# The rows of V of a head pair written by GpSimd in slot 7 in place of 3, and stored from slot 9 in place of 5

### Which function is being tuned?

```
proj = h @ w_qkvf                          # q, k, v, forget logits; 16 heads of 64
logf = log_sigmoid(f + b_f);  cum = cumsum(logf)
s = q.k / 8 + cum_q - cum_k, masked;  p = softmax(s);  o = p.v
x += o @ w_o;  x += (silu(h @ w_g) * (h @ w_u)) @ w_out
```

### What was edited?

POOL's call of `v_rows(i)` moves from slot 3 to slot 7, and ACT's call of `store_values(i)` from slot 5, after `total(i, 5)`, to slot 9, between `high_turned(i, 4)` and `normalise(i, 3)`. Every wait stays as it was, and SP's program is the same.

```
                     b, r = phase(i, n)
-                    if n == 3:
+                    if n == 7:
                         v_rows(i)
...
                 exponentials(i, 5)
                 high_turned(i, 0)
                 total(i, 5)
-                store_values(i)
                 sample(5)
...
                 exponentials(i, 9)
                 output_halves(i, 3)
                 high_turned(i, 4)
+                store_values(i)
                 normalise(i, 3)
                 sample(9)
```

### What does the profiler show before the change?

The page is one execution under the profiler, slowest core; times in us unless marked ns, Lnnn a source line. Parts: engine busy times, 40 slices in busy tenths (PEclk is TensorE's granted clock), DMA queues, the critical chain, the costliest instruction groups (busy, mean ns, idle before and its releaser), DMA issues.

```text
span 2801.2 us, 44064 instructions
## 1 busy us (share of the span) xinstructions
PE 2676.4 (96%) x17524; PEld 2474.0 (88%) x17524; DVE 1044.1 (37%) x1221; ACT 891.2 (32%) x1557; POOL 1104.1 (39%) x488
## 2 busy tenths in 40 slices
PE   6898999999779999999999999999999999999997
PEld 4666666666579999999999999999999999999997
DVE  4665666666542321221221333443232122122223
ACT  4366655666732321111111231111232111111123
POOL 2765666765224332332332452222433233233334
PEclk9999999999899999999999999999999999999999
DMA  8666777777551111111111121111111111211112
GB/s 275 213 228 237 238 273 265 243 248 239 175 202 45 45 43 55 45 41 49 42 48 53 32 59 46 45 45 46 45 45 38 53 45 38 60 42 41 53 34 80
DMA packets 279581, 290.64 MB, mean 104 GB/s; under 512 B 12915, under 2 KB 238292, under 8 KB 279334
## 3 DMA queue, kind: packets, MB, share of 16 engines
q1 hardware_dynamic: 256898, 271.17, 30.3%
q10 hardware_dynamic: 22420, 16.82, 1.9%
q0 software_dynamic: 144, 1.05, 0.1%
HBM read 267.76 MB, written 21.28 MB: 103 GB/s over the span
## 4 chain that ended last, share of the span: by engine, by line
PE 81%; DMA 5%; POOL 5%; DVE 3%; ACT 3%; issue 2%; SPq 1%; ACTq 0%; DVEq 0%; POOLq 0%
PE PS L1298 70%; POOL kpage L698 3%; PE PS L1517 2%; DMA kpage<-in_cache_k 2%; PE PS L1519 2%; PE PS L1518 2%; PE PS L1456 1%; DMA vpage<-in_cache_v 1%; PE PS L1420 1%; ACT probs L942 1%; PE PS L1479 1%; POOL w_lo L688 1%; DMA out<-raw 1%; DVE nmax L1899 1%; DVE s_raw L1855 1%
## 5 line engine op out<-in xcount | busy, mean ns | idle before, releaser
L671 POOL TENSOR_TENSOR w_lo<-raw,w_hi 128x1024 fp32r<-128x1024 f32 x192 | 463.2, 2412 | 1204.0 <-ACT w_hi L849 1204.0
L849 ACT ACTIVATE w_hi<-raw 128x1024 fp32r<-128x1024 f32 x192 | 203.8, 1061 | 1253.7 <-PE PS L1298 1242.8
L1298 PE MATMUL PS<-a_hi,w_hi 128*128 128x344 f32 x2688 | 570.5, 321 | 1.1 <-ACT rinv L880 1.1
L1298 PE MATMUL PS<-a_lo,w_hi 128*128 128x344 f32 x2688 | 570.3, 320 | 0.0
L1298 PE MATMUL PS<-a_hi,w_lo 128*128 128x344 f32 x2688 | 567.5, 319 | 0.0
L1761 DVE SCALAR_TENSOR_TENSOR t<-PS,rinv 128x1032 f32<-128x1032 f32 x112 | 138.1, 1233 | 876.0 <-PE PS L1298 874.5
L1298 PEld LDWEIGHTS PS<-a_lo,w_hi 128*128 128x128 f32 x2688 | 455.0, 189 | 0.0
L1298 PEld LDWEIGHTS PS<-a_hi,w_hi 128*128 128x128 f32 x2688 | 452.2, 188 | 1.3 <-ACT rinv L880 1.3
L1298 PEld LDWEIGHTS PS<-a_hi,w_lo 128*128 128x128 f32 x2688 | 447.8, 188 | 0.0
L698 POOL TENSOR_TENSOR kpage<-kpage,q_bc 128x1024 f32<-128x1024 f32 x128 | 304.9, 2397 | 126.2 <-DMA kpage<-in_cache_k 95.6
L1298 PE MATMUL PS<-b_hi,w_hi 128*128 128x344 f32 x1440 | 307.8, 322 | 11.0 <-DVE b_lo L2130 10.9
(11 more groups left out here) (249 smaller groups left out, 2894.8 us busy)
## 6 DMA issues: line engine op xcount, KB each, us to landing
kpage<-in_cache_k SPq DMA_DIRECT2D x128, 512.0 KB, 4.5
vpage<-in_cache_v SPq DMA_DIRECT2D x128, 512.0 KB, 5.1
raw<-in_w_ffn_in SPq DMA_DIRECT2D x88, 512.0 KB, 3.8
raw<-in_attn_w_qkvf SPq DMA_DIRECT2D x24, 512.0 KB, 5.0
vpage<-in_attn_w_qkvf SPq DMA_DIRECT2D x24, 512.0 KB, 5.3
raw<-in_w_ffn_out SPq DMA_DIRECT2D x32, 384.0 KB, 3.4
raw<-in_conv_w_in SPq DMA_DIRECT2D x24, 512.0 KB, 3.8
raw<-in_w_ffn_out SPq DMA_DIRECT2D x32, 320.0 KB, 3.1
```

Of the source, the lines that this page charges most:

```text
L671: gp.tensor_tensor(w_lo[s][:, 0:kts, 0:cols], raw[s][:, 0:kts, 0:cols], w_hi[s][:, 0:kts, 0:cols].bitcast(F32), ALU.subtract).then_inc(w_l ...
L849: act.activation(w_hi[s][:, :, 0:cols], raw[s][:, :, 0:cols], ACT.Copy).then_inc(w_hid[s], 1)
L1298: ins = pe.matmul(g[:, b, :], w[:, k, :], x[:, k, b * TB:(b + 1) * TB], start=k == 0 and n == 0, stop=k == kts - 1 and n == 2)
```

### What were the times without the change?

| | us |
|---|---|
| median of 3 runs | 2801.71 (2798.23 to 2802.04) |
| the profiled execution | 2803.01 |
| its span | 2801.2 |
| PE busy (matmuls) | 2676.4 (96%) |
| DVE, ACT, POOL busy | 1044.1, 891.2, 1104.1 |
| of the chain that ended last: PE, L1298 | 70% |
| of the chain: POOL, L698; DMA of K pages; DMA of V pages | 3%, 2%, 1% |

### What was predicted before the run?

Later layers' matmuls hold 70% of the chain, untouched; attention's last pair runs at the pace of hand-overs. 11.2 - 0.4 + 0.4 + 1.8 = 13.0 us on 2803.0 gives 2816.0 profiled, 2814.7 median; range 2805 to 2823.

### What happened to the run time?

Run time stayed within half a per cent, up by 0.36%.

| | before | after |
|---|---|---|
| median of 6 runs, us | 2802.40 (2798.23 to 2805.12) | 2812.24 (2811.51 to 2813.43) |
| the profiled execution, us | 2803.01 | 2811.51 |
| its span, us | 2801.2 | 2809.8 |

The ratio is 1.0036, with a 95% interval of 1.0023 to 1.0049: 9.84 us slower, where 13.0 were forecast. The loss is not spread evenly over the span. I mark three points in the span: ACT's first copy of the rows of k in pair 0 (L1016), the same in pair 7, and the last store of an output (L1009). Before they stand at 113.72, 722.45 and 790.92 us, after at 112.28, 721.52 and 799.52. So pairs 0 to 6 took 608.73 and 609.24 us, and the last pair took 68.47 and 78.00 us: 9.53 us longer.

The account below looks back on a forecast made before the run.

Parts of the forecast that it names:

- The blocked queue: Last pair, slot 8: SP waits for the late value store before loading raw[1] and page 7; PE waits behind; 11.2 us.
- 10.3 us of hold: Last pair: page 7 there at 776.3 against 766.0 before, holding PE 10.3 us.
- The store's start: Last pair, slot 9: store issued at 766.4 in place of 748.2, ahead of the normalisation.
- Page 7's landing: Last pair: page 7's load taken as 5.4 us, since the weight load goes in front; alone it took 4.58.
- The store's own 3.4: Last pair: the store lands 3.4 us after issue as before, the DMA queues being as empty.
- The clock as charged: Last pair, after PE's idle stretch: lower clock loses 1.4 us, bounds 0 and 1.7.
- The credit of 0.5: Last pair: pages 8 and 9 in place when PE resumes, shortening a later wait; 0.5 us gained, bounds 0 and 1.16.
- ScalarE's wait beside PE's: Last pair, end of slot 9: ScalarE's wait for raw[1] ends with PE's for page 7, so counted once.
- the single terms (-0.4, +0.4, +1.8): Pairs 0 to 6: POOL's shorter waits gain 0.4 us, its later adds cost 0.4, crowded DMA engines cost 1.8.
- the gain by POOL: Rival, mainly pairs 4 and 6: POOL's key-store waits were on the path; 10.4 us faster, 2791; chance 0.06.
- crowding at its full price: Rival, slots 9 and 10: four crowded pairs each pay 2.0 us; 11.2 + 8 = 19, 2821; chance 0.12.
- The Trainium skill's rule: DMA engines alternate queues packet by packet; four crowded pairs would pay 7.2 us in place of 1.8, ending at 2820.

Follow-up runs that it names:

- experiments 2: Kernel before with only the last pair's value store moved from slot 5 to slot 9: 2809.99 us, ratio 1.0037.
- 4: Changed kernel with the last pair's SP waits and raw[1] load behind slot 11's page loads, ACT's raw[1] copy in slot 14: 2803.84 us, ratio 1.0008.
- experiment 6: Changed kernel with only ACT's copy of raw[1] moved from slot 9 to slot 14 of the last pair: 2814.84 us; run again, 2811.17 us.
- experiment 3: Kernel before with only the value stores of pairs 0 to 6 moved to slot 9, POOL's add in slot 3: 2802.98 us, ratio 1.0003.
- 9: Kernel before with SP's waits and raw[1] load behind slot 11's page loads and ACT's raw[1] copy in slot 14, last pair: 2801.12 us, ratio 1.0008.
- slot 7 or 8: Changed kernel with the last pair's store in slot 7 (2811.95 us) or in slot 8 (2812.40 us; run again, 2810.26 us).
- the change's second run: Changed kernel unaltered, run again as the base for the second run with the last pair's store in slot 8: 2810.64 us, ratio 1.0028.
- experiment 8: Changed kernel with the last pair's store begun at the end of slot 7: 2811.95 us, ratio 1.0033.

### Why was the prediction right?

*The blocked queue.* The mechanism was the forecast one, and experiments 2 and 4 show it from both sides. Of the forecast's 10.3 us of hold, 7.93 came: page 7 is taken 43.57 us into the pair before, 51.50 after. Two terms were too large.
- The store's start. I read the store as starting ahead of the normalisation, 43.96 us into the pair; it started at 42.60, 1.36 earlier, because ACT started the transfer ahead of three copies that stand before it in the program and had not run yet. The wrong step was that what stands ahead of a transfer in ACT's program has ended when it starts.
- Page 7's landing, 4.43 for 5.4. I let it suffer from the weight load ahead of it. But with SP blocked no other load was under way (share 0.05 from 760 to 765 us), and the weight load itself took 3.8 for 6.6.

The store's own 3.4 (3.22) and SP's 1.1 to the page (1.21) were right.

*The corrections.* Behind page 7 another 9.53 - 7.93 = 1.60 us were lost, for 0.9 forecast. The clock as charged: (775 - 773.02) x 0.50 + 5 x 0.15 = 1.7 us of full-speed time, for 1.4. The credit of 0.5 came as 0.3: I had read only the 1.16 of the earlier trace rows, but with 0.47 and 0.56 the waits behind page 7 were 2.19 before, and they are 0.20 + 1.69 = 1.89 after. The two make 1.4 of the 1.60; the other 0.2 I leave open.

*ScalarE's wait beside PE's,* counted once: right, by experiment 6. Its size was not: ACT waited 4.03 us for raw[1] where I had named some 8, since the store started 1.36 us earlier and the weight load took 3.8 for 6.6.

*Pairs 0 to 6:* +1.8 forecast, +0.5 in the two profiles, nothing measurable in experiment 3. The three profiles with all the early pairs as before gave 608.73, 606.73 and 603.66 us (before, 2 and 9), in the mean 606.4. The ten with them as in the change gave 605.49 to 611.61, in the mean 608.0, and experiment 3 gave 608.89. PE's waits for V pages in these pairs are 16.9 to 17.8 us in the three, and 17.7 to 21.4, in the mean 1.6 more, in the other eleven. That is the way and about the size of the 1.8 charged for crowding, but the lengths overlap, so the single terms (-0.4, +0.4, +1.8) stay unproved in size. Two rivals fell in experiments 2 and 3, the gain by POOL and crowding at its full price: 29.5 us of POOL's 35.1 came back as other waits, and the fuller DMA engines held PE up by some 2 us and not by 8. The Trainium skill's rule that would have made it 2820 (same page and section as above) bears on how long two transfers take; it says nothing on whether anyone waits for them, and in the two stretches shown PE was as busy as before.

*The sum:* 9.53 in the last pair for 11.2, 0.5 for 1.8 in the others, and -1.44 ahead of pair 0, which the edit does not touch (that point scatters from 111.42 to 115.08 us over all profiles): 8.6 us of span, where 13.0 were forecast, and 9.84 between the medians.

*Open:* what the last pair takes in the runs with slot 7 or 8 that were only timed. Their medians lie 4 to 6 us above their profiled executions, which were the fastest or second fastest of their runs, so the table may show these slots at their best. A landing of the store that changes with the loads beside it would do that, but only profiled executions show landings. Their spread of 8 to 12 us proves nothing by itself: the 20 runs of the kernel before on the same chip as slot 7 spread from 2796.92 to 2812.10, and pairs 0 to 6 alone scatter by 6 us in ten profiles. It is the change's own runs that agree unusually well, within 3.

### What carries over to other kernels?

Before a store is moved, look for who waits for its landing, and above all which engine holds that wait: on a queue that issues loads in order, everything written behind the wait is late too, also loads for other buffers. A wait that costs nothing today hides the slack that it has (here 6.5 us, from the landing at 751.6 to SP's arrival at 758.08); by that reading a store may move by that much, counted at its landing, and no further; no run here put a landing inside that gap. A long wait of an engine beside it (POOL's 35 us) was worth nothing here, because the next things that it waits for came no earlier.

### What did the runs show of the hardware?

- ACT starts a transfer before earlier arithmetic of its program has run: 764.12 for a store behind four copies of which the last two began at 764.89. In the change's second run it is the same: 762.55 and 763.31.
- The same kind of store, 512 KB, lands after 3.2 to 11.6 us. All value stores of the kernel after, pairs 0 to 7:

```profile
DMA to landing us min/median/max: 3.2/3.5/11.6
```

- The 3.2 is that of the last pair, with the engines at 0.05 in the 5 us around its start; the 11.6 is that of pair 5, with the engines at 0.96 (598.5 to 604.5 us).
- A store on ACT's queue, started 0.4 us after a load on SP's, moved no packet for its first 2.8 us, while SP's queue moved 128 (experiment 8).
- The weight load took 3.8 us behind the blocked queue, and 6.6 in the open one.
